# Second layer's q, k and v as seven-block pairs in the gates stage, with the attention as one loop

### Which function is being tuned?

```python
h = _rmsnorm(x, pre_g)
proj = jnp.einsum('bld,de->ble', h, w_in)
z_ssm, xbc, dt_raw, q, k, v, f_raw, z_att, g_ssm, g_att = jnp.split(proj, ...)
...
fcum = jnp.cumsum(log_f, axis=-1)
for blk in range(8):                      # 128 queries, 16 heads of 64
    s = einsum('bhqd,bhkd->bhqk', q[blk], k[:, :, :q1]) * scale
    s = s + fcum[..., q0:q1, None] - fcum[..., None, :q1]
    s = jnp.where(kpos <= qpos, s, -inf)
    outs.append(einsum('bhqk,bhkd->bhqd', softmax(s), v[:, :, :q1]))
y_att = o * silu(z_att)
merged = sigmoid(g_ssm) * (y_ssm @ w_branch_ssm) + sigmoid(g_att) * (y_att @ w_branch_att)
out = merged @ w_out
return x + _rmsnorm(out, post_g)
```

### What does the change do?

- The stage of gates gets twelve more seven-block pairs: (k0,k1), (k2,k3), (k4,k5), (k6,k7) and (q0,v0) to (q7,v7). Their results are split into high and low parts there and stored to HBM (six new tensors); v is also turned into tokens there.
- The second attention is one loop of 128 blocks. Each head's q, k, v parts are loaded from HBM; the stacking on ScalarE and VectorE goes. Fillers are ga 7 in the first steps, then the eight dense bs products, one of 16 steps in each block, instead of q, k, v.
- z of block 7 is made in the state-space stage. The products with za and with gs move from the last stage into the loop, on VectorE.
- The mask stays an operation of VectorE, moved behind the reciprocal and the addition of the outputs, with a wait on the row maximum before it.
- The last stage begins with ba 0 and 1 together.

```diff
-    s += [("w", "k", 0), ("w", "v", 0), ("w", "q", 0)]
-    for p in range(1, 8):
-        s += [("w", "v", p), ("w", "q", p), ("w", "k", p)]
-    s += [("w", "ga", 7), ("w", "za", 7)]
+    s += [("w", "za", 7), ("w", "ga", 7)]
...
-GATE_PAIRS = [(("gs", 4), ("gs", 5)), (("gs", 6), ("gs", 7)), (("za", 0), ("za", 1)),
...
+GATE_PAIRS = [(("gs", 4), ("gs", 5)), (("gs", 6), ("gs", 7))]
+GATE_PAIRS += [(("k", n), ("k", n + 1)) for n in (0, 2, 4, 6)]
+GATE_PAIRS += [(("q", n), ("v", n)) for n in range(8)]
...
+def fills(s):
+    if s < 6:
+        return (3, 4, 3, 2, 2, 1, 1, 0)[s + 2]
+    return 1 if 16 <= s < 128 else 0
...
 (TensorE, attend2)
-        for p in range(8):
-            self.run(late)
-            self.to_tokens(8, [("vraw", p, 0), ("vraw", p, 1)], 2, ("v2", p))
-            self.empties(2, ("vstack2", p))
...
+        for s in range(-2, 130):
+            if s + 2 < 128:
+                sc(s + 2)
+            if s >= 3 and s % 2 == 1:
+                g = s - 2
+                hi, lo, _ = pt2(K, (g // 2) % 2)
+                self.back(2, g, 7 - g % 8, hi, lo, 6 + g // 8 % 2, True, (("values", g // 8),))
+            if s >= 16 and s % 16 == 0:
+                self.flush()
+                if s < 128:
+                    self.fillers = [by_halves(("bs", s // 16 - 1), ys, "m1")]
...
+            self.fill(4 if s >= 126 else fills(s))
...
+            if 0 <= s < 128:
+                self.turn(2, s, 7 - s % 8, PROB[s % 3], True)
...
 (VectorE, gates)
+            if st.parted(i, t):
+                self.wait_ge(*K.at("rhi", i, t))
+                self.wait_ge(*K.at(*st.before(i, t, 22)))
+                self.op.scalar_tensor_tensor(
+                    out=K.wrr(22), in0=ps, scalar=0.125 if st.kind(i, t) == "q" else 1.0,
+                    in1=K.wrr(21).bitcast(F32), op0=ALU.mult, op1=ALU.subtract
+                    ).then_inc(*self.done("gated_by", i, t))
...
 (VectorE, attend2)
+            if s + 2 < 128:
+                g = s + 2
+                self.top(2, g, g // 8, 7 - g % 8, PROB[g % 3], True)
+            if 0 <= s + 1 < 128:
+                self.soft(2, s + 1)
+            if s >= 3 and s % 2 == 1:
+                g = s - 2
+                self.back(2, g, g // 8, 7 - g % 8, w(YA[g // 16 % 2]))
...
+            if s + 3 < 128:
+                self.mask((s + 3) // 8, 7 - (s + 3) % 8)
+            if s > 2 and s % 16 == 2:
+                self.gated_heads(s // 16 - 1, GS2)
...
+            self.fill(4 if s >= 126 else fills(s) if s >= 16 else 0)
+            if 0 <= s < 128:
+                self.turn(2, s, 7 - s % 8, pt2(K, (s // 2) % 2), True)
...
 (mask)
+        if qt < 7:
+            self.wait_ge(*K.at("top", 2, g - 1))
...
 (TensorE, last)
+        self.two(("ba", 0), 0, ("ba", 1), 1, ya)
```

More of the change, by code:

```diff
@@ L339, in bank, with kind, parted, holds @@
         return 4 + (7 * i + k) % 4
+    def kind(self, i, t):
+        return self.pairs[i][t][0]
+    def parted(self, i, t):
+        return i >= 0 and self.kind(i, t) in ("q", "k", "v")
+    def holds(self, i, t):
+        return (21, 22) if self.parted(i, t) else (21,) if t else (22,)
+    def before(self, i, t, tile):
+        while True:
+            i, t = (i, 1) if t == 0 else (i - 1, 0)
+            if i < 0:
+                return ("stored_gs", 2 if tile == 21 else 3)
+            if tile in self.holds(i, t):
+                return ("stored_gated", i, t, tile)
     def read(self, i, k):
@@ L969, in ffn, with turn_values @@
             self.emptied[b] = (("bias", n), ("conv", n))
+    def turn_values(self, st, i):
+        K = self.K
+        if not st.parted(i, 1) or st.kind(i, 1) != "v":
+            return
+        for h in (0, 1):
+            self.consts()
+            self.wait_ge(*K.at("vraw", i))
+            for c in range(4 * h, 4 * h + 4):
+                t = self.op.transpose(K.ps[0][:, c * 128:(c + 1) * 128],
+                                      K.w(21)[:, c * 128:(c + 1) * 128], K.c_id)
+            t.then_inc(*self.done("turned", ("v2", i), h))
     def seven(self, st, i):
@@ L974, in seven @@
         for k in range(7):
+            if k == 1 and st is K.gate:
+                self.turn_values(st, i - 1)
             bk = st.bank(i, k)
@@ L1143, in first @@
             else:
-                yield from self.keys(0)
+                yield from self.dense(("za", 7), 0, x)
+                self.empties(0, ("zasilu", 7))
         def norm(g):
@@ L1231, in attend2, with by_halves @@
         x = self.hidden("ssm")
[L1233 to L1237, removed]
         def ys(j, h):
             return K.hth(j), K.htl(j), (("ys", j, h),)
-        def silu_z(p):
+        def by_halves(key, x, label):
             for h in (0, 1):
[L1244 to L1247, removed]
@@ L1265, in attend2 @@
-        self.empties(1, ("qraw", 0, 0), ("qraw", 0, 1))
-        for p in range(8):
-            self.run(late)
-            self.to_tokens(8, [("vraw", p, 0), ("vraw", p, 1)], 2, ("v2", p))
-            self.empties(2, ("vstack2", p))
[L1270 to L1302, removed]
@@ new lines, in by_halves, with sc @@
+                yield from self.dense(key, 3, x, halves=(h,), bank=1)
+                self.emptied[7] = ((label, key[1], h),)
+        def sc(g):
+            h = g // 8
+            k = 2 + 2 * (h % 2)
+            self.scores(2, g, h, 7 - g % 8, h % 2, k, k + 1, True, (("qk", h),))
+        self.run(self.late)
+        self.fillers = [by_halves(("ga", 7), x, "gatanh")]
+        for s in range(-2, 130):
[9 more added lines that the diff above has]
+                    self.fillers = [by_halves(("bs", s // 16 - 1), ys, "m1")]
+            if s == 126:
+                self.flush()
+                self.fillers = [by_halves(("bs", 7), ys, "m1")]
+            self.fill(4 if s >= 126 else fills(s))
+            if s == -2:
+                next(self.side)
+            if s == -1:
+                for _ in range(4):
+                    next(self.side)
+            if 0 <= s < 128:
+                self.turn(2, s, 7 - s % 8, PROB[s % 3], True)
+            if s == 1:
+                for _ in self.side:
+                    pass
@@ L1318, in merged @@
         def merged(j, h):
             return K.hth(j), K.htl(j), (("hi", "merged", j, h), ("lo", "merged", j, h))
+        self.two(("ba", 0), 0, ("ba", 1), 1, ya)
         for n in range(8):
[L1322 to L1327, removed]
+            pair = n % 2 if n < 2 else 2 + n % 2
+            if n >= 2:
+                self.run(self.dense(("ba", n), pair, ya))
@@ L1953, in gated, with values @@
         def gated(i, t):
+            ps = K.ps[0 if t else 1][:, :]
+            tile = st.holds(i, t)[0]
             for name in ("C21", "C22") if t else ("C11", "C12"):
                 self.wait_ge(*K.at(name, "gate", i))
-            if i:
-                self.wait_ge(*K.at("stored_gated", i - 1, t))
-            else:
-                self.wait_ge(*K.at("stored_gs", 2 if t else 3))
-            self.op.activation(w(21 if t else 22), K.ps[0 if t else 1][:, :], ACT.Tanh,
-                               scale=0.5).then_inc(*self.done("gated", i, t))
+            self.wait_ge(*K.at(*st.before(i, t, tile)))
+            if not st.parted(i, t):
+                self.op.activation(w(tile), ps, ACT.Tanh,
+                                   scale=0.5).then_inc(*self.done("gated", i, t))
+            elif st.kind(i, t) == "v":
+                self.op.activation(w(tile), ps, ACT.Copy).then_inc(*self.done("vraw", i))
+            else:
+                self.op.activation(K.wrr(tile), ps, ACT.Copy,
+                                   scale=0.125 if st.kind(i, t) == "q" else 1.0
+                                   ).then_inc(*self.done("rhi", i, t))
+        def values(i):
+            if not st.parted(i, 1) or st.kind(i, 1) != "v":
+                return
+            self.wait_ge(*K.at("turned", ("v2", i), 1))
+            self.wait_ge(*K.at(*st.before(i, 1, 22)))
+            for hh in (0, 1):
+                self.op.activation(v3(K.wrr(21 + hh))[:, :, 0:64],
+                                   v3(K.ps[0][:, :])[:, :, 64 * hh:64 * hh + 64],
+                                   ACT.Copy).then_inc(*self.done("vhi", i, hh))
         self.fetch(("gs", 2), 0)
@@ L1985, in gates @@
         for i in range(st.n):
-            if i:
+            if i and not st.parted(i - 1, 0):
                 gated(i - 1, 0)
@@ new lines, in attend2 @@
+        self.op.activation(w(1), K.ps[0][:, :], ACT.Tanh,
+                           scale=0.5).then_inc(*self.done("zatanh", 7))
+        self.fillers = [gate(7)]
+        for s in range(-2, 130):
+            if s >= 3 and s % 2 == 1:
+                g = s - 2
+                if g == 1:
+                    self.wait_ge(*K.at("stored_yh", 6))
+                    self.wait_ge(*K.at("ylo", 3, 0))
+                elif g == 17:
+                    self.wait_ge(*K.at("stored_ys", 7))
+                elif g % 16 == 1:
```

(268 more changed lines are left out.)

414 lines of the change are left out of this document (96 added, 318 removed), and 3 rows, old and new, of the table SCRATCH.

### What did one profiled run look like?

How to read it: one execution, slowest core, us unless ns; L and a number is a source line. 1 busy time by engine, 2 the same in 40 slices (tenths; PEclk the granted TensorE clock), 3 DMA queues, 4 the chain that set the end, 5 groups by cost and what they waited for, 6 DMA issues and landing times.

```text
span 2586.5 us, 32804 instructions
## 1 busy us (share of the span) xinstructions
PE 2510.2 (97%) x12818; PEld 2103.8 (81%) x12818; DVE 1618.7 (63%) x2541; ACT 1217.1 (47%) x1856; POOL 1135.5 (44%) x759
## 2 busy tenths in 40 slices
PE   5999999999999999999999999999999999999998
PEld 3788898877888888878788888888888888888886
DVE  7564998487555656675833366666776777754343
ACT  4343888344444443332533345544666666642132
POOL 0322544428787773444487334224332223325233
PEclk9999999999999999999999999999999999999999
DMA  6134001322221226553333322212111111157442
GB/s 274 66 108 145 1 1 66 114 79 93 90 82 74 90 102 238 185 175 106 109 109 119 122 74 80 92 66 98 58 50 63 61 58 50 58 208 272 150 183 98
DMA packets 84458, 275.81 MB, mean 107 GB/s; under 512 B 9392, under 2 KB 9520, under 8 KB 84304
## 3 DMA queue, kind: packets, MB, share of 16 engines
q1 hardware_dynamic: 84304, 273.71, 29.9%
HBM read 219.54 MB, written 54.13 MB: 106 GB/s over the span
## 4 chain that ended last, share of the span: by engine, by line
PE 77%; DVE 11%; ACT 5%; DMA 2%; issue 2%; POOL 1%; SPq 1%; DVEq 0%; ACTq 0%; POOLq 0%
PE ps L614 11%; PE ps L616 11%; PE ps L615 11%; PE ps L985 7%; PE ps L987 7%; PE ps L986 7%; PE ps L848 5%; PE ps L825 4%; PE ps L1042 2%; PE ps L806 2%; PE ps L807 2%; DVE wf L3055 2%; PE ps L1044 2%; PE ps L1043 2%; DVE wr L2397 1%
## 5 line engine op out<-in xcount | busy, mean ns | idle before, releaser
L3386 POOL TENSOR_TENSOR hl<-raw,hl 128x1024 fp32r<-128x1024 f32 x161 | 405.4, 2520 | 919.9 <-ACT hl L1401 919.7
L614 PE MATMUL ps<-ht,hl 128*128 128x512 f32 x1552 | 627.7, 404 | 16.6 <-DVE ht L2446 9.5
L616 PE MATMUL ps<-ht,hl 128*128 128x512 f32 x1552 | 608.3, 392 | 0.0
L615 PE MATMUL ps<-ht,hl 128*128 128x512 f32 x1552 | 607.4, 391 | 0.0
L614 PEld LDWEIGHTS ps<-ht,hl 128*128 128x128 f32 x1552 | 293.2, 189 | 78.1 <-DVE ht L2446 9.6
L616 PEld LDWEIGHTS ps<-ht,hl 128*128 128x128 f32 x1552 | 292.6, 189 | 63.8
L615 PEld LDWEIGHTS ps<-ht,hl 128*128 128x128 f32 x1552 | 293.3, 189 | 55.9 <-issue 1.4
L3462 POOL TENSOR_SCALAR wf<-wf,st 128x1024 f32<-128x1024 f32 (+1 forms) x192 | 168.9, 879 | 315.7 <-DVE st L2586 315.6
L1401 ACT ACTIVATE hl<-raw 128x1024 fp32r<-128x1024 f32 x163 | 171.5, 1054 | 176.1 <-PE ps L1044 67.0
L2386 DVE TENSOR_TENSOR ps<-ps,wf 128x512 f32<-128x512 f32 x116 | 80.8, 697 | 152.1 <-PE ps L987 151.9
L2600 DVE TENSOR_TENSOR wr<-ps,wr 128x512 fp32r<-128x512 f32 x192 | 101.0, 554 | 89.8 <-ACT wr L1657 87.3
(11 more groups left out here) (286 smaller groups left out, 5313.0 us busy)
## 6 DMA issues: line engine op xcount, KB each, us to landing
raw<-in_wst SPq DMA_DIRECT2D x243, 512.0 KB, 3.5
wf<-scratch_rows SPq DMA_DIRECT2D x32, 512.0 KB, 5.4
scratch_g<-wf SPq DMA_DIRECT2D x22, 512.0 KB, 2.6
wf<-scratch_g SPq DMA_DIRECT2D x44, 256.0 KB, 4.3
wf<-in_xT SPq DMA_DIRECT2D x16, 512.0 KB, 7.6
htf<-in_wst SPq DMA_DIRECT2D x16, 512.0 KB, 15.4
scratch_ys<-wr SPq DMA_DIRECT2D x16, 512.0 KB, 4.6
ht<-scratch_ys SPq DMA_DIRECT2D x32, 256.0 KB, 5.8
```

Source lines behind the costliest of these rows:

```text
L614: self.op.matmul(out, wh, xh[:, c], start=(j == 0), stop=False)
L615: self.op.matmul(out, wh, xl[:, c], start=False, stop=False)
L616: t = self.op.matmul(out, wl, xh[:, c], start=False, stop=(j == kt - 1))
L3386: self.op.tensor_tensor(K.hl[:, u * 2048 + 1024:u * 2048 + 2048], K.raw[:, i % 3 * 1024:(i % 3 + 1) * 1024], hi.bitcast(F32), ALU.subtract ...
```

### What were the times without the change?

| | us |
|---|---|
| time, median of 3 runs (2587.3 to 2592.93) | 2590.81 |
| span of the profiled execution | 2586.5 |
| PE busy | 2510.2 (97%) |
| DVE busy | 1618.7 (63%) |
| ACT busy | 1217.1 (47%) |
| POOL busy | 1135.5 (44%) |

### What happened to the run time?

Change in run time: +2.8%.

The changed kernel takes 2663.31 us (median of 4 runs, 2659.29 to 2666.04) against 2590.18 us: ratio 1.0282, 95% interval 1.0267 to 1.0296. It is 73 us slower.

A forecast was written before the change was run, and what follows sets the result against it. TensorE bounds the kernel before, VectorE the new loop. Before: 483 + 32 + 86 = 601 us; after: 227 + 11 + 385 = 623 us, 22 us more. Likeliest 2610 us, range 2572 to 2640.

The forecast's parts named there:

- a few us either way: Second attention loop: starting and ending it without dense work was to cost only a few us either way.
- the 10% of waits: New attention loop: VectorE's waits on ScalarE's copies partly remain, taken as 10% on 350 us, an attention of 385 us.
- 24 dense blocks become 12 pairs: 32 us saved on TensorE: Gates stage: 24 dense blocks (259 us) become 12 seven-block pairs (227 us), saving TensorE 144 matmuls, 32 us.
- VectorE becomes the limit at 350 us: New attention loop: VectorE needs 329 us plus about 20 for products with gs and za; TensorE needs 317 us.
- The attention before takes 483 us: Old second attention: 79 to 80 blocks in the 300 us stretch, 3.77 us each, so 128 take 483 us.
- bs leaves the last stage: 86 us less: Behind the old attention: 86 us of bs, counted in the 601 us before and absent there after.
- The mask may get shorter beside a quieter GpSimd: Strongest other way: VectorE nearly without waits, 411 ns mask shorter, loop 340 us, kernel about 2568 us; faster given 0.27.

### Why was the prediction wrong?

The forecast was 2610 us (2572 to 2640), a slow-down of about 20 us. The direction was right, and so was the kind of cause, a loop held up by VectorE's work and its waits. The size was not: 2663 us.

**The step that failed.** The prediction let starting and ending the loop without dense work cost "a few us either way". The start measured 36 us. In the profiled runs the forecast of 22 us more is short of the measured 77.4 by 55 us, which are: 20 in the new loop (36 at its start and 5 in one head, less what the steady pace was better than the 10% of waits), 15 in the old loop, which was taken as too long, 12 behind the loop, and 12.5 up to the end of the gates (3.8 of them before anything that the change touches), less 4.5 between the gates and the loop.

**Main cause.** The loop of the second attention takes 394.5 us for its 128 blocks, and with what the other stretches gave it would have had to take 317 us to break even in the profiled run (394.5 less 77.4). Two things keep it long. (1) Its steady pace is 22.3 us for a head of eight blocks, though TensorE and VectorE are each busy only 86% of it, 19.2 us: the two work in program order and hand each block to one another, and with q, k and v gone there is too little dense work to fill TensorE's waits. Measured: without the 128 mask operations, about 0.46 us each or 58.5 us in all on VectorE, a head took 20.3 us and the kernel 2631 us, 32 us less; with 25 us of TensorE's filler work left out instead, a head took 22.1 us and the kernel 2653 us, 10 us less. So a little over half of VectorE's time went through to the end. Of TensorE's, 3 us came off the steady pace and 5 off a single head, and its clock fell from 0.99 to 0.96 with less to do, which took back part of the gain. Without the masks TensorE was busy 94% of the time, so both engines stand close to the limit. Which hand-over costs how much (the number of banks, how many blocks the scores run ahead) was not tried. (2) The first two heads took 45.0 and 35.8 us, 36 us more than two later ones. Leaving out the 8 MB of loads of the state-space results took 20 us off the kernel, to 2644 us, 16 of them in the second head.

**Step by step.**

- *24 dense blocks become 12 pairs: 32 us saved on TensorE.* Right: 12,818 matmuls became 12,674, and the stretch of pairs runs 679 matmuls in 150 us with TensorE never idle. The stage grew by 235.7 us (239.5 less the 3.8 us that the run was late before it), not by 227. The turning of v into tokens moved there too, 64 transposes, which at the 0.115 us a transposed block that the trace shows are 7 us. The sum had left out that they now stand where TensorE is full.
- *VectorE becomes the limit at 350 us.* Half right. The prediction added up durations, and those of VectorE's small operations overlap: in the 300 us of the old loop that it read, the groups sum to 245 us where the engine was busy 219. From busy time VectorE needs 19.2 us a head, 307 us, and TensorE the same. It is a tie, not one limit, and the waits come on top of both.
- *10% of waits, 385 us for the loop and the last product bs 7.* Without bs 7 that is 374 us, and 394.5 were measured. The steady pace was better than forecast: 16 heads at 22.3 us are 357 us. What the step lacked is the start, put at "a few us either way". It measured 36 us, and the seventh head (head 6) another 5 us.
- *The attention before takes 483 us.* Too long: the figure came from 79 blocks in a window of 300 us, and from first to last maximum it was 467.7 us. That alone is 15 us of the miss, since the old loop is what the change was said to shorten. The rate was right for seven of the eight pairs of heads, about 61 us each, but such a pair consists of 38 us from its first maximum to its last and 22.6 us until the next one, and the last pair has none behind it; its maxima span 42.7 us. Within the 38 us the old loop ran 15 blocks, 2.5 us each, with TensorE busy 37.8 us, 68 of its matmuls dense ones. What the new loop could win was the seven gaps of 22.6 us, and its slower pace of 2.79 us a block gave part of that back.
- *bs leaves the last stage: 86 us less.* Between the last maximum and the end 63 us went, where 75 were in the sum (86 less the bs 7 that stays there). The work did go: 1152 matmuls of dense products stood behind the last maximum before and 825 after, 327 fewer, 74 us. But TensorE was idle 20 us of this stretch, where it had been 13.5, and its clock was lower at the hand-over to ba: it waits 5.0 us for VectorE there and does 19 matmuls in 10 us, at a granted clock of 0.79.
- *The mask may get shorter beside a quieter GpSimd* (the strongest other way, 2568 us). The opposite: put behind the reciprocal it starts together with GpSimd's scaling of the same step, which waits for that reciprocal. In the steady window 22 of 84 masks ran into that scaling and took 0.64 to 1.07 us. The mean grew to 467 ns. Moving the mask back in front of the reciprocal gave 330 ns, shorter than the old 411 as the prediction had hoped, and 13 us of time. So the one part of the change that looked like a mere reordering is worth 13 of the 73 us.

What the start consists of: SyncE issues all loads from one queue. In the changed kernel, the 32 loads of the state-space results (scratch_ys) stand ahead of v (scratch_vb) for head 1 (start, duration, both in us):

```profile
2088.51 0.79 SPq L4073 DMA_DIRECT2D scratch_ga<-wf  x1
2089.34 18.03 SPq L4123 DMA_DIRECT2D ht<-scratch_ys  x32
2107.42 0.43 SPq L4029 DMA_DIRECT2D wr<-scratch_vb  x1
```

The v load was issued at 2107.42 and waited for until 2120.2 us, with all DMA engines at full share. The order in the queue isn't the whole matter: with these loads moved behind v a wait as long, 13.2 us, stood at the load of za one head later, and the kernel took 2655 us. Only with the loads gone did it vanish.

Left open: the 22 us by which head 0 is longer than a steady head. They stayed with all six edits that were timed (head 0 took 42.8 to 45.1 us). About a third of them can be read from the trace. The store of the last group of the state-space stage holds SyncE until GpSimd's second subtraction is done. The gate rows of head 1 (scratch_rows), which its first mask needs, are issued only behind that store, and VectorE waits 7.66 us for them:

```profile
2080.33 7.67 SPq L3954 DMA_DIRECT2D scratch_ys<-wr  x2
2088.04 0.43 SPq L4020 DMA_DIRECT2D wf<-scratch_rows  x1
...
2093.66 0.29 DVE L2534 TENSOR_TENSOR wf<-wf,maskr 128x128 f32<-128x128 f32 x1 [7.66 <-DMA wf<-scratch_rows]
```

This wait, 6.5 to 8.3 us, stands in every one of the six other traces too, so no edit touched it. For the rest, in the stretch of head 0 TensorE runs at 0.80 of its clock and does more filler matmuls than in a steady head (39 against 24), the last group's norm of the state-space stage and two subtractions of 2.35 us on GpSimd stand between the first blocks, and the dense v 0 and q 0 that covered this norm before are gone. All of this was read from the trace and not tried.

Head 6 of the changed kernel took 5 us more in the profiled run than in three others (without the state-space loads, with a third of the fillers' work left out, with the mask in front). Its chain of waits runs through the store of m1 and the load of za, and the product that needs this load then falls on a GpSimd operation and takes 3.34 us, where it took 1.22 or 1.23 us in those three:

```profile
2223.57 4.92 DMA scratch_m<-wf
2228.51 3.59 DMA wf<-scratch_za
...
2232.00 2.39 POOL L3346 TENSOR_TENSOR hl<-raw,hl 128x1024 fp32r<-128x1024 f32 x1
...
2232.12 3.34 DVE L3245 SCALAR_TENSOR_TENSOR wf<-wf 128x1024 f32<-128x1024 f32 x1 [0.79 <-DMA wf<-scratch_za]
```

That explains some 2 of the 5 us; the rest has no shown cause.

### What carries over to other kernels?

Dense work that runs between the blocks of a dependent loop is what pays for the loop's waits: before taking it out, compare the busy time of each engine for a block of the bare loop. If the two largest are nearly equal, the pace lies above both (here, in one case, by 16%). A stage that loses its cover also loses it at its two ends; give the first iterations their own sum, with the loads that are issued there and the tail of the stage before. The same holds for a load that stands in a queue behind a store which waits for the stage before. When a cheap operation is moved within an engine's order, ask what the neighbouring engine starts at that moment.

### What did the runs show of the hardware?

- A VectorE operation with both inputs in SBUF was held by a GpSimd operation until it ended. The mask of 128 columns takes 0.27 us beside an idle GpSimd; here, in the changed kernel, it takes 1.13 us and ends at 2329.77 us, just behind a GpSimd operation that ends at 2329.63. All 26 masks between 2160 and 2400 us that took over 0.6 us end in the same way, 0.12 to 0.16 us behind the end of a GpSimd operation:

```profile
2327.24 2.39 POOL L3346 TENSOR_TENSOR hl<-raw,hl 128x1024 fp32r<-128x1024 f32 x1
...
2328.64 1.13 DVE L2534 TENSOR_TENSOR wf<-wf,maskr 128x128 f32<-128x128 f32 x1
```

  The row maximum, with one input in PSUM, kept its median (748 ns before and after) through all of this. The Trainium skill, GPSIMD Engine Reference, section Specifications, says that GpSimd's SBUF interfaces are shared with VectorE and contend with instructions that have two SBUF inputs; the traces agree.
- One queue took 18.03 us to issue 32 loads of 256 KB. In the kernel with these loads put later, 16 of them took 7.55 us to issue and the next 16, begun 7.5 us after, took 13.11 us. The DMA engines were at full share in both stretches, so the difference is not that; that issuing waits once many loads are outstanding is a guess that no run here tests.
- With TensorE busy two thirds of the time, the granted clock of the first 100 us of the loop was 0.79, and single slices of 10 us were near the lower of its two levels (1.2 of 2.4 GHz): 0.52 where TensorE had stood still for 6.2 us, 0.55 in a slice without a matmul. At the lower level, from 2061.6 to 2064.3 us, matmuls of 512 columns followed each other in 0.43 us in place of 0.23. In the steady part, with 86% busy, the clock was 0.99, and 0.96 with 83% busy, when a third of the fillers' work was left out.
